# Every sixth weight chunk of 80 to 135 multiplied unsplit, in full fp32

## What was changed

Of chunks 80 to 135, those with a remainder of 5 by six (83, 89, 95, 101, 107, 113, 119, 125, 131: nine) are not split. TensorE waits for the load itself and multiplies the chunk as it lies in `landing`, two matmuls in full fp32 in place of four in fp32r. ScalarE and VectorE leave these chunks out, and the five `w_hi` buffers and the counters go by the number of split chunks alone.

```diff
--- before.py
+++ after.py
@@ -105,6 +105,8 @@
     LEVELS = 7
 
     EARLY = 4 * CPB
+
+    UNSPLIT = [c for c in range(CPB * AT_CB, C_MLP) if c % 6 == 5]
 
     GDN_STEPS = 30
     GDN_SPAN = [30, 50]
@@ -356,6 +358,18 @@
             before = [o for o in range(c) if slot(o) == slot(c)]
             return before[-1] + 1 if before else TAIL_END if slot(c) >= RING else 0
 
+        def splits(c):
+
+            return c - sum(1 for o in UNSPLIT if o < c)
+
+        def hi_slot(c):
+            return splits(c) % HI
+
+        def hi_free(c):
+
+            before = [o for o in range(c) if o not in UNSPLIT and hi_slot(o) == hi_slot(c)]
+            return before[-1] + 1 if before else 0
+
         def low(c):
 
             i = slot(c) - RING
@@ -365,7 +379,7 @@
             return t[:, (i % CT) * CT:(i % CT + 1) * CT].rearrange("p k (t c) -> p (k t) c", c=P)
 
         def high(c):
-            return w_hi[:, c % HI].rearrange("p j (t c) -> p (j t) c", c=P)
+            return w_hi[:, hi_slot(c)].rearrange("p j (t c) -> p (j t) c", c=P)
 
         def raw(c):
 
@@ -377,7 +391,7 @@
 
         def narrow(c):
 
-            return [w[:, :, 0:KVW + BA] for w in (w_hi[:, c % HI], ring[:, slot(c)])]
+            return [w[:, :, 0:KVW + BA] for w in (w_hi[:, hi_slot(c)], ring[:, slot(c)])]
 
         def width(c):
             return KVW + BA if c < CPB else NB
@@ -503,12 +517,12 @@
         def _(act):
             def hi_of(c):
 
-                if c >= CHUNKS:
+                if c >= CHUNKS or c in UNSPLIT:
                     return
                 act.wait_ge(raw_loaded[c % FLYING], raw_value(c))
-                if c >= HI:
-
-                    act.wait_ge(chunk_done, c - HI + 1)
+                if hi_free(c) > 0:
+
+                    act.wait_ge(chunk_done, hi_free(c))
                 if c < CPB:
                     w_h, w_l = narrow(c)
                     act.activation(w_h, raw(c), ACT.Copy).then_inc(hi_ready, 1)
@@ -796,9 +810,9 @@
         def _(dve):
             def lo_of(c):
 
-                if c >= CHUNKS:
+                if c >= CHUNKS or c in UNSPLIT:
                     return
-                dve.wait_ge(hi_ready, c + 1)
+                dve.wait_ge(hi_ready, splits(c) + 1)
                 if c < CPB:
                     w_h, w_l = narrow(c)
                     dve.tensor_tensor(w_l, raw(c), w_h.bitcast(F32), ALU.subtract).then_inc(lo_ready, 1)
@@ -1146,9 +1160,19 @@
                 return pe.matmul(o, lo, w_h, start=False, stop=k == KT - 1)
 
             def two(c, left, j, bank, first, last):
+                if c in UNSPLIT:
+                    return pe.matmul(tiles(bank, CT), left.bitcast(F32), raw(c)[:, j * CT:(j + 1) * CT],
+                                     start=first, stop=last)
                 w_h, w_l = (w[:, j * CT:(j + 1) * CT] for w in (high(c), low(c)))
                 pe.matmul(tiles(bank, CT), left, w_h, start=first, stop=False)
                 return pe.matmul(tiles(bank, CT), left, w_l, start=False, stop=last)
+
+            def whole_or_split(c):
+
+                if c in UNSPLIT:
+                    pe.wait_ge(raw_loaded[c % FLYING], raw_value(c))
+                else:
+                    pe.wait_ge(lo_ready, splits(c) + 1)
 
             def w_in_chunk(c):
                 b, i = c // CPB, c % CPB
@@ -1156,7 +1180,7 @@
                     pe.wait_ge(pair_free, b - 1)
                 if b == 0:
                     pe.wait_ge(h_lo_ready, i + 1)
-                pe.wait_ge(lo_ready, c + 1)
+                whole_or_split(c)
                 kind = BLOCKS[b][0]
                 if b == AT_AQ and i == 0:
                     pe.wait_ge(h_own_ready, 1)
```

## The program it belongs to

```python
h = rms_norm(x, norm1_g)
proj = jnp.einsum('bsd,de->bse', h, w_in)      # 6,416 columns: conv, attention, delta rule, gates
...                                            # short convolution, banded attention, gated delta rule
mix = jnp.concatenate([yc, ya, yg], axis=-1)
x = x + jnp.einsum('bse,ed->bsd', mix, w_out)
h2 = rms_norm(x, norm2_g)
hid = jnp.square(jax.nn.relu(jnp.einsum('bsd,df->bsf', h2, w_up)))      # w_up 2048 x 8192
return x + jnp.einsum('bsf,fd->bsd', hid, w_down)
```

## Where the time went without the edit

| | |
|---|---|
| measured time, median of 3 | 645.96 us (645.89 to 647.35) |
| the profiled execution | 641.19 us, span of its slowest core 639.1 us |
| busy share of the span | TensorE 84%, VectorE 81%, ScalarE 67%, GpSimd 11% |
| ScalarE rounding a chunk (L516) | 1,054 ns each |
| VectorE subtracting (L806) | 1,220 to 1,271 ns each |
| a load of 512 KB, from issue to landing | 11.9 to 12.3 us |
| DMA moved | 175.72 MB, mean 275 GB/s; 345 GB/s at most in a fortieth of the span |
| chain that ended last | DMA 43%, TensorE 25%, VectorE 19%, ScalarE 7%, issue 5% |

### Its profile

One profiled execution on the slowest core, in us unless ns is written; L12 is line 12 of the kernel. 1 busy time (PEld: TensorE's weight loads), 2 busy tenths in 40 slices (PEclk: granted clock), 3 DMA queues, 4 the chain that ended last, 5 costly groups with the idle time before them and its releaser, 6 DMA issues.

```text
span 639.1 us, 7464 instructions; the slowest of 8 cores (632.5 to 639.1 us)
## 1 busy us (share of the span) xinstructions
PE 534.5 (84%) x2478; PEld 398.4 (62%) x2478; DVE 519.2 (81%) x618; ACT 428.3 (67%) x548; POOL 68.6 (11%) x91
## 2 busy tenths in 40 slices
PE   3899887898899898688799689998987778778876
PEld 3787675787688666467686476665654445455544
DVE  3787867677975879978689899999988878788875
ACT  4856457715353977368578778888867767677664
POOL 1298131011100300311000000000000000000000
PEclk9999998898999999889899979999999999989999
DMA  8999877444336678998799989999999999999993
GB/s 231 330 329 319 220 240 263 132 136 147 123 133 190 227 209 276 321 350 261 227 270 322 345 280 330 347 317 333 346 313 342 345 306 347 339 318 342 324 328 135
DMA packets 50214, 175.72 MB, mean 275 GB/s; under 512 B 5472, under 2 KB 8064, under 8 KB 50176
## 3 DMA queue, kind: packets, MB, share of 16 engines
q1 hardware_dynamic: 49120, 172.38, 82.3%
q10 hardware_dynamic: 1056, 2.86, 2.1%
HBM read 174.94 MB, written 0.28 MB: 274 GB/s over the span
## 4 chain that ended last, share of the span: by engine, by line
DMA 43%; PE 25%; DVE 19%; ACT 7%; issue 5%; POOL 1%; ACTq 0%; SPq 0%; DVEq 0%
DMA landing<-in_weights 27%; DMA late_landing<-in_weights 12%; DVE ring L806 9%; PE main L1144 5%; PE main L1145 4%; PE main L1146 4%; ACT w_hi L516 4%; DMA buf<-gate_rows 2%; PE main L1150 2%; DVE gdn_k L978 1%; PE main L1151 1%; DMA landing<-in_w_kv 1%; PE side L1411 1%; PE side L1402 1%; DVE h_hi L806 1%
## 5 line engine op out<-in xcount | busy, mean ns | idle before, releaser
L806 DVE TENSOR_TENSOR ring<-landing,w_hi 128x1024 fp32r<-128x1024 f32 x247 | 307.6, 1271 | 70.7 <-ACT w_hi L516 69.5
L516 ACT ACTIVATE w_hi<-landing 128x1024 fp32r<-128x1024 f32 x247 | 254.2, 1054 | 54.2 <-DMA landing<-in_weights 31.4
L1150 PE MATMUL side<-w_hi,h_own 128*128 128x512 f32 x256 | 113.1, 442 | 29.6 <-DVE ring L806 12.6
L1144 PE MATMUL main<-w_hi,h_hi 128*128 128x512 f32 (+1 forms) x224 | 91.6, 409 | 23.1 <-DVE ring L804 11.7
L1150 PEld LDWEIGHTS side<-w_hi,h_own 128*128 128x128 f32 x256 | 49.5, 193 | 74.2 <-DVE ring L806 35.2
L1150 PE MATMUL main<-w_hi,mix 128*128 128x512 f32 x192 | 82.8, 431 | 7.3 <-DVE ring L806 3.7
L516 ACT ACTIVATE w_hi<-late_landing 128x1024 fp32r<-128x1024 f32 x73 | 75.1, 1054 | 18.3 <-DMA late_landing<-in_weights 16.4
L1146 PE MATMUL main<-w_hi,h_lo 128*128 128x512 f32 (+1 forms) x224 | 86.5, 386 | 0.0
L1145 PE MATMUL main<-ring,h_hi 128*128 128x512 f32 (+1 forms) x224 | 86.4, 386 | 0.0
L1151 PE MATMUL side<-ring,h_own 128*128 128x512 f32 x170 | 68.5, 403 | 0.0
L1144 PEld LDWEIGHTS main<-w_hi,h_hi 128*128 128x128 f32 x224 | 44.0, 196 | 35.2 <-issue 14.0
(11 more groups left out here) (259 smaller groups left out, 658.0 us busy)
## 6 DMA issues: line engine op xcount, KB each, us to landing
landing<-in_weights SPq DMA_DIRECT2D x247, 512.0 KB, 11.9
late_landing<-in_weights SPq DMA_DIRECT2D x73, 512.0 KB, 12.3
landing<-in_w_kv SPq DMA_DIRECT2D x8, 272.0 KB, 10.1
buf<-in_x_t SPq DMA_DIRECT2D x4, 512.0 KB, 10.0
buf<-gate_rows ACTq DMA_DIRECT2D x4, 512.0 KB, 7.7
x_sb<-in_x_own_t ACTq DMA_DIRECT2D x1, 512.0 KB, 8.6
out<-buf SPq DMA_DIRECT2D x2, 128.0 KB, 1.7
band<-in_mask ACTq DMA_DIRECT2D x1, 128.0 KB, 6.9
```

Of the source, the lines that this page charges most:

```text
L516: act.activation(high(c), raw(c), ACT.Copy).then_inc(hi_ready, 1)
L806: dve.tensor_tensor(low(c), raw(c), high(c).bitcast(F32), ALU.subtract).then_inc(lo_ready, 1)
L1144: pe.matmul(o, hi, w_h, start=k == 0, stop=False)
L1150: pe.matmul(tiles(bank, CT), left, w_h, start=first, stop=False)
```

## On the chip

Faster: a run takes 0.74% less time than it did.

| | before | after | ratio, 95% interval |
|---|---|---|---|
| first comparison | 646.34 us | 643.55 us | 0.9926 (0.9902 to 0.995) |
| second comparison | 642.16 us | 634.44 us | 0.9872 (0.9845 to 0.99) |

The ratios leave disturbed executions out, so they don't follow exactly from the medians. The kernel is faster: 0.74%, or 4.8 us of 646, in the first comparison, and 1.28%, or 8.2 us of 642, in the second. The two intervals don't overlap; what is known of that stands at the end of the experiments.

What follows compares the result with a forecast made beforehand. Until 378 us loads wait for TensorE to free slots, with VectorE nearly fully busy; then loads alone bound the kernel. Nine unsplit chunks at 0.6 us, 5 us, the last two bringing less, gave 641.0 us, between 636.5 and 646.0.

Steps and rivals of the forecast that it cites:

- The end is set by the chain of loads: From 378 us loads alone run to the end; bringing TensorE's chunk near 140 forward brings the end forward by as much.
- about 12 us of room before 378 us: Between 240 and 378 us the DMA has about 12 us of room: 28% of 300 to 320 us, next to none later.
- An unsplit chunk costs TensorE 1.73 us in place of 0.92: Chunks 83 to 131: about 0.8 us more each on TensorE, 7 us for nine, mostly falling into its waits for VectorE.
- The way to slower that was named: TensorE pays 0.8 us per chunk ahead of the delta rule's matmuls: nearly 3 us added, 649 us; chance of slower 0.11.
- A skipped subtraction or copy is worth 0.6 us each chunk, 5 us in all: Chunks 83 to 131: VectorE loses 1.22 us and ScalarE 1.05 us per chunk; 0.6 us counted for each of nine.
- A part of TensorE's 0.8 us a chunk had been taken off the gain: Where chunks run back to back, the gain is 1.22 us less a part of TensorE's extra 0.8 us.
- The last chunks bring less, because the DMA is full there: The last two of the nine chunks bring less; the DMA has next to no room in 340 to 360 us.
- VectorE is the engine that bounds: VectorE bounds 240 to 360 us, 94% busy in 240 to 280 us; its skips alone were expected to gain 3 to 5 us.

Runs made afterwards that it cites:

- first comparison: The change against the kernel before, on a chip that isn't known: 643.55 against 646.34 us, ratio 0.9926.
- second comparison: The unaltered change measured again against the kernel before, on the chip of the run with nine chunks moved to 203 to 251: 634.44 against 642.16 us, ratio 0.9872.

## Looking back

### Why the prediction held, and which term was too small

The forecast was 641.0 us, 5 us less than before; measured were 643.55 against 646.34 us in the first comparison. The change is 0.74% faster there (ratio 0.9926, interval 0.9902 to 0.995), 4.8 us, and 1.28% (0.9872, interval 0.9845 to 0.99), 8.2 us, in the second (634.44 against 642.16 us). **The main cause: between 240 and 360 us the kernel runs at the pace of VectorE's subtractions and ScalarE's copies, and nine of each are gone from there.** With nine subtractions and nine copies left out and TensorE's work kept as short as before, the kernel was 8.5 us faster; with the nine chunks multiplied in full fp32 but all subtractions and copies still made it took 642.16 us against 642.13. Two traces of the change show the stretch from chunk 74 to the second norm at 127.1 and 127.2 us, against 134.6 before; VectorE's busy time in it fell from 113.8 to 104.3 and 104.5 us (all means of the eight cores).

- *The end is set by the chain of loads, which is released by TensorE's chunk near 140; so time won before it is won at the end.* This held. The nine chunks moved to 203 to 251, into the part where loads are the chain, gave a ratio of 0.9989 (0.9968 to 1.0011), although the same busy time was gone. Against that kernel the change was ahead by 5.0 loads at 400 us and by 4.75 at 600 us, at 1.55 us a load 7.4 us. One trace goes against it: in the first profiled execution of the change a lead of 3.4 loads at 380 us was gone at 600 us (318.1 against 318.0 issued), and the cause of that is open.

- *The loads have about 12 us of room before 378 us, enough for the gain.* This held: they followed, and the DMA share from 280 to 320 us, mean of the cores, rose from 0.78 to 0.94 and 0.90 in the two traces of the change.

- *An unsplit chunk costs TensorE 1.73 us in place of 0.92, mostly hidden in its waits for VectorE.* The size held to a hundredth: four records took 1.72 us. The hiding held too, more fully than it was charged: in the stretch the change took 127.1 and 127.2 us, and 127.0 us with TensorE's old time. The way to slower that was named, TensorE paying its 0.8 us ahead of the delta rule's matmuls, did not come: with the full fp32 multiplication alone, all copies and subtractions kept, TensorE was busy for 4.9 us more in the stretch and idle for 4.4 us less, and the time stayed within its interval (ratio 0.9998, 0.9971 to 1.0025).

- *A skipped subtraction or copy is worth 0.6 us each chunk, 5 us in all.* This is the term that was too small. The stretch lost 7.4 us in the trace of the first comparison and 7.5 in that of the second, or 0.8 us a chunk. A part of TensorE's 0.8 us a chunk had been taken off the gain, and of such a part the runs show nothing, to within the 1.6 us for all nine that the interval leaves. That the total of 5 us lay close to the 4.8 us of the first comparison was luck: the second gave 8.2 us with the same saving in the stretch, 3 us more than forecast. In the first, at least the profiled execution of the change was held up outside the stretch (it entered it 2.7 us later than the kernel before had, and issued 137.4 loads after 380 us against 140.6); what caused that is open.

- *The last chunks bring less, because the DMA is full there.* They do bring less: up to chunk 109 five unsplit chunks saved 5.3 to 5.5 us (79.0 to 73.7 and 73.5), over 1 us each, and the four behind them 2.1 and 2.0 us, half a microsecond each. The reason isn't borne out for this stretch: in the stretch no core shows a wait of TensorE, VectorE or ScalarE for a load (of over 0.15 us), before or after. Up to chunk 109 VectorE's busy time fell by 4.9 and 5.2 us with its idle time the same (12.9 before, 12.5 and 12.6 after), so all of it was won. Behind it the busy time fell by 4.4 us but the idle time rose from 7.9 to 10.2 and 10.3 us: VectorE waits longer for ScalarE's copies (7.8 to 9.8 us), and ScalarE longer for TensorE's results, the delta rule's above all (8.7 to 11.1 and 11.3 us).

- *VectorE is the engine that bounds.* In part. With nine subtractions left out and all copies made the kernel was 5.5 us faster (0.9914, 0.9879 to 0.9949), with nine copies left out and all subtractions made 1.8 us (0.9972, 0.9947 to 0.9997). In the stretch that is 3.4 and 0.2 us, but 7.4 and 7.5 us with both. The rest comes only when both are gone: with the copies still made VectorE waits for ScalarE's copies for 23.7 us in the stretch, with both gone for 20.4 us. In the runs with one of the two left TensorE also waits for it before an unsplit chunk; what that costs by itself wasn't measured.

The Trainium skill, "VectorE: DVE Perf Modes", section "The TRN2 errata — SBUF-src ops pay a fixed extra latency per instruction", states (N + 151) / 0.96 ns for a fp32 `tensor_tensor` addition. For 1,024 elements that is, as an estimate, 1,224 ns. This case's trace agrees, for a subtraction that writes fp32r: 1.22 us in the timelines, while the means of whole groups run from 1,220 to 1,277 ns.

### What to carry to other kernels

Before an engine's extra time is added to a sum, see in the timeline whether that engine stands idle for another one beside it: here 0.8 us more for each of nine chunks on TensorE left no mark, as it was idle for 23.5 of 134.6 us in that stretch, though busy 84% of the span. When two engines work on the same chunk one behind the other, take the work off both: here the subtractions alone gave 3.4 us in the stretch, the copies alone 0.2 and both 7.4. When loads bound the end of a kernel, the question for every saving is whether it lies ahead of the last load that had to wait for a free slot; counting the loads issued by a given time shows a gain and whether it lasts. And repeat the whole comparison, the kernel before included, before the size of a change of about one per cent is quoted: here it was 0.74% and 1.28%.

### What the runs showed of the hardware

A full fp32 matmul of 512 columns is two records 0.43 us apart, 0.86 us in all (four records in 1.72 us) at the granted clock of 1.00 (2.4 GHz), where an fp32r matmul follows the one before after 0.23 us. Split operands in fp32r, two matmuls on 128 columns that hold the high and the low half of 64 tokens, therefore take a little over half of TensorE's time of the one full fp32 matmul that replaces them. What had not been expected is that nine such chunks in full fp32 between 240 and 345 us, with every copy and subtraction still made, leave no mark on the time (ratio 0.9998, 0.9971 to 1.0025).
